# Modulation beside attention: turned columns kept in two PSUM banks until the last output stage, ScalarE's copies put behind the decays, and the opening's small tables loaded earlier

## What was changed

Four edits:

1. The turned columns of a group stay in its bank: each of a bank's 14 groups has its own columns behind the first 384 (`turned`: six further on per pair of groups). A group no longer waits for the bias of the group two before, but for ScalarE's copy of that group (`mod_took`).
2. `dve_bias` is called once, at the end of the last output stage. It waits for all 28 turns, adds the biases in four instructions (two for the groups of one unit, two for 13 groups each) and forms the three gains. The 28 additions and three gains between other work go.
3. In the attention ScalarE copies group n-2 behind the decays of level n, not ahead of them.
4. In the opening the four tables are loaded behind the first 12 of the 16 modulation units, ahead of the last four and of the ring's six.

```diff
-            for u in range(MOD_FIRST):
+            def load(u):
                 sp.dma_start(ring[:, u, :], a.w_mod[0][u]).then_inc(landed[u], 16)
-            for u in range(RING):
-                load_unit(k, sp, u)
+
+            for u in range(12):
+                load(u)
             for dst, src in ((k.both[:, :, :], a.both), (k.fox_b[:, :], a.fox_b),
                              (k.gdn_ab[:, :], a.gdn_ab), (k.alpha[:, :], a.gla_w_alpha2_2[0])):
                 sp.dma_start(dst, src).then_inc(s.tables, 16)
+            for u in range(12, MOD_FIRST):
+                load(u)
+            for u in range(RING):
+                load_unit(k, sp, u)
             sp.wait_ge(s.tables, 16 * 4)
...
+    def turned(self, g, n):
+
+        at = 3 * P + 6 * (g // 2)
+        return self.k.bank[self.banks[g % 2]][:, at:at + 2 * n]
+
     def pe_group(self, pe, g):
 
         k, (u0, n) = self.k, self.groups[g]
         if g >= 2:
-            pe.wait_ge(k.mod_biased, g - 1)
+            pe.wait_ge(k.mod_took, g - 1)
...
-            last = pe.matmul(k.bank[self.banks[g % 2]][:, 3 * P + 2 * i:3 * P + 2 * i + 2], self.rows[:, g % 2, i * P:(i + 1) * P], k.const("fold"),
-                             start=True, stop=True)
+            last = pe.matmul(self.turned(g, n)[:, 2 * i:2 * i + 2], self.rows[:, g % 2, i * P:(i + 1) * P], k.const("fold"), start=True, stop=True)
...
-    def dve_bias(self, dve, g):
-        k, (u0, n) = self.k, self.groups[g]
-        m = u0 - self.first + MOD_FIRST
-        dve.wait_ge(k.mod_turned, g + 1)
-        bias = k.small("b_mod")[:, m:m + n].unsqueeze(2).broadcast_to([P, n, 2])
+    def dve_bias(self, dve):
+        k = self.k
+        dve.wait_ge(k.mod_turned, len(self.groups))
         mods = k.mods[:, :, :, :].rearrange("p l c q -> p (l c) q")
-        dve.tensor_tensor(mods[:, m:m + n, :], k.bank[self.banks[g % 2]][:, 3 * P:3 * P + 2 * n].rearrange("p (c q) -> p c q", q=2),
-                          bias, ALU.add).then_inc(k.mod_biased, 1)
-        for l, which, end in ((0, 1, 39), (1, 0, 63), (1, 1, 87)):
-            if m <= end < m + n:
-                dve.wait_ge(k.mod_biased, g + 1)
-                gain_of(k, dve, l, which)
+        bias = k.small("b_mod")
+        ends, pairs = (0, len(self.groups) - 1), (len(self.groups) - 2) // 2
+        for g in ends:
+            m = self.groups[g][0] - self.first + MOD_FIRST
+            dve.tensor_tensor(mods[:, m, :], self.turned(g, 1), bias[:, m:m + 1].broadcast_to([P, 2]), ALU.add)
+        inner = slice(MOD_FIRST + 1, MOD_FIRST + 1 + 6 * pairs)
+        for half in range(2):
+            at = 3 * P + 6 * half
...
+            turned = k.bank[self.banks[1 - half]][:, at:at + 6 * pairs].rearrange("p (j six q) -> p j six q", six=3, q=2)
+            last = dve.tensor_tensor(part, turned, by, ALU.add)
+        last.then_inc(k.mod_biased, 1)
+        dve.wait_ge(k.mod_biased, 1)
+        for l, which in ((0, 1), (1, 0), (1, 1)):
+            gain_of(k, dve, l, which)
...
             for n, m in enumerate(levels):
-                if mod and n >= 2:
-                    mod.act_take(act, share[n - 2])
                 if m == 0:
                     continue
...
+                if mod and n >= 2:
+                    mod.act_take(act, share[n - 2])
...
-                if mod and n >= 3:
-                    mod.dve_bias(dve, share[n - 3])
             take(levels[NS - 1])
-            if mod:
-                for g in share[NS - 3:]:
-                    mod.dve_bias(dve, g)
...
             dve.tensor_tensor(out, rstd[:, :].rearrange("p (h t) -> p h t", h=HG_HEADS), gate, ALU.mult)
-            for g in late:
-                mod.dve_bias(dve, g)
+            if mod and from_state:
+                mod.dve_bias(dve)
```

More of the change, by code:

```diff
@@ L764, in pe_turn @@
     def pe_turn(self, pe, g):
-        k, n = self.k, self.groups[g][1]
+        k, (u0, n) = self.k, self.groups[g]
         pe.wait_ge(k.mod_took, g + 1)
         for i in range(n):
-            last = pe.matmul(k.bank[self.banks[g % 2]][:, 3 * P + 2 * i:3 * P + 2 * i + 2], self.rows[:, g % 2, i * P:(i + 1) * P], k.const("fold"),
-                             start=True, stop=True)
+            last = pe.matmul(self.turned(g, n)[:, 2 * i:2 * i + 2], self.rows[:, g % 2, i * P:(i + 1) * P], k.const("fold"), start=True, stop=True)
         last.then_inc(k.mod_turned, 1)
@@ L778, in act_take @@
         act.copy(self.rows[:, g % 2, 0:n * P], k.bank[self.banks[g % 2]][:, 0:n * P]).then_inc(k.mod_took, 1)
-    def dve_bias(self, dve, g):
-        k, (u0, n) = self.k, self.groups[g]
-        m = u0 - self.first + MOD_FIRST
-        dve.wait_ge(k.mod_turned, g + 1)
-        bias = k.small("b_mod")[:, m:m + n].unsqueeze(2).broadcast_to([P, n, 2])
-        mods = k.mods[:, :, :, :].rearrange("p l c q -> p (l c) q")
-        dve.tensor_tensor(mods[:, m:m + n, :], k.bank[self.banks[g % 2]][:, 3 * P:3 * P + 2 * n].rearrange("p (c q) -> p c q", q=2),
-                          bias, ALU.add).then_inc(k.mod_biased, 1)
-        for l, which, end in ((0, 1, 39), (1, 0, 63), (1, 1, 87)):
-            if m <= end < m + n:
-                dve.wait_ge(k.mod_biased, g + 1)
-                gain_of(k, dve, l, which)
+    def dve_bias(self, dve):
+        k = self.k
+        dve.wait_ge(k.mod_turned, len(self.groups))
+        mods = k.mods[:, :, :, :].rearrange("p l c q -> p (l c) q")
+        bias = k.small("b_mod")
[6 more added lines that the diff above has]
+            at = 3 * P + 6 * half
+            own = slice(3 * half, 3 * half + 3)
+            part = mods[:, inner, :].rearrange("p (j six) q -> p j six q", six=6)[:, :, own, :]
+            by = bias[:, inner].rearrange("p (j six) -> p j six", six=6)[:, :, own].unsqueeze(3).broadcast_to([P, pairs, 3, 2])
+            turned = k.bank[self.banks[1 - half]][:, at:at + 6 * pairs].rearrange("p (j six q) -> p j six q", six=3, q=2)
[4 more added lines that the diff above has]
+            gain_of(k, dve, l, which)
 def both_ways(gain):
@@ L1110, in _ @@
                 last.then_inc(s.fed, 1)
-            for g in early:
-                mod.dve_bias(dve, g)
             dve.wait_ge(s.root, 1)
```

## What the kernel has to compute

```python
cond_x = jax.nn.silu(c)
cond_c = jax.nn.silu(c_ctx)
for l in range(DEPTH):                                  # 2 layers
    mod_x = (cond_x @ w_mod[l] + b_mod[l])[:, None, :]  # w_mod[l]: 1024 x 6144
    mod_c = (cond_c @ w_mod[l] + b_mod[l])[None, None, :]
    sh1x, sc1x, g1x, sh2x, sc2x, g2x = jnp.split(mod_x, N_MOD, axis=-1)
    ...
    hc = modulate(rms_norm(xc, norm1_g[l]), sh1c, sc1c)
    yc, s_f, s_b = token_mixer(hc, w_in[l], w_out[l], conv_w[l], lbf, lbb, zero_state, zero_state, seq_conv)
    xc = xc + g1c * yc
    ...

def gla_chunk(q, k, v, logf, s0):
    b = jnp.cumsum(logf, axis=2)
    diff = b[:, :, :, None] - b[:, :, None, :]
    decay = jnp.where(mask, jnp.exp(jnp.where(mask, diff, 0.0)), 0.0)
    att = jnp.einsum('bnthk,bntshk,bnshk->bnhts', q, decay, k)
    o_intra = jnp.einsum('bnhts,bnshv->bnthv', att, v)
```

## Where the time went without the edit

| | us |
|---|---|
| median of 3 runs | 4619.26 (4613.15 to 4621.56) |
| the profiled execution | 4619.19 |
| its span in the profile | 4617.4 |
| PE busy | 3837.1 (83%) |
| DVE busy | 2823.6 (61%) |
| ACT busy | 1873.8 (41%) |
| POOL busy | 961.4 (21%) |
| mean granted TensorE clock | 0.964 of full speed |

### Profiler output for the unedited kernel

One profiled execution on the slowest core, in us unless ns is written; L12 is line 12 of the kernel. 1 busy time (PEld: TensorE's weight loads), 2 busy tenths in 40 slices (PEclk: granted clock), 3 DMA queues, 4 the chain that ended last, 5 costly groups with the idle time before them and its releaser, 6 DMA issues. The chain is left out here.

```text
span 4617.4 us, 59006 instructions
## 1 busy us (share of the span) xinstructions
PE 3837.1 (83%) x21515; PEld 2775.0 (60%) x21515; DVE 2823.6 (61%) x5963; ACT 1873.8 (41%) x4420; POOL 961.4 (21%) x910
## 2 busy tenths in 40 slices
PE   7955887777777777796877777799999998999999
PEld 5833763233223222386832222489988997998899
DVE  4533556676666666566666666566566675564665
ACT  5333323333333333364433333355344454444553
POOL 0012114444344434303144444000010001000000
PEclk9977999999999999998999999999999999999999
DMA  5243359999999999830699999534543551254355
GB/s 199 82 168 138 123 211 421 421 419 417 416 414 411 416 418 416 332 119 29 214 421 421 421 418 414 193 101 147 165 137 105 165 160 56 70 170 148 100 161 151
DMA packets 205746, 1143.78 MB, mean 248 GB/s; under 512 B 24064, under 2 KB 25600, under 8 KB 106640
## 3 DMA queue, kind: packets, MB, share of 16 engines
q0 software_dynamic: 110592, 805.36, 42.2%
q1 hardware_dynamic: 94864, 334.65, 22.8%
HBM read 1138.87 MB, written 1.05 MB: 247 GB/s over the span
## 5 line engine op out<-in xcount | busy, mean ns | idle before, releaser
L1556 PE MATMUL bank<-rows,diag 128*128 128x512 f32 x2304 | 1075.7, 611 | 373.2 <-ACT diag L1615 373.2
L442 PE MATMUL bank<-x_high,w_high 128*128 128x272 f32 (+3 forms) x3464 | 1062.7, 307 | 11.0 <-DVE w_low L512 7.2
L442 PE MATMUL bank<-x_high,w_low 128*128 128x272 f32 (+3 forms) x3464 | 1047.2, 302 | 0.0
L442 PE MATMUL bank<-x_low,w_high 128*128 128x272 f32 (+3 forms) x3464 | 1044.7, 302 | 0.0
L1556 PEld LDWEIGHTS bank<-rows,diag 128*128 128x128 f32 x2304 | 420.2, 192 | 1021.8 <-ACT diag L1615 591.9
L1662 DVE CUSTOM_DVE_ANT_0 junk<-rows,hT 128x1024 f32<-128x1024 f32 x576 | 705.6, 1225 | 409.8 <-DMA rows<-in_peer_uv,expert 405.8
L469 ACT CAST w_high<-ring 128x1024 fp32r<-128x1024 f32 (+2 forms) x541 | 554.0, 1028 | 856.5 <-PE bank L442 816.2
L512 DVE TENSOR_TENSOR w_low<-ring,w_high 128x1024 fp32r<-128x1024 f32 (+2 forms) x541 | 647.2, 1199 | 347.2 <-ACT w_high L469 346.0
L1512 POOL DMA_INDIRECT rows<-in_peer_uv,expert x576 | 606.7, 1053 | 1099.6 <-PE bank L1556 798.7
L442 PEld LDWEIGHTS bank<-x_high,w_high 128*128 128x128 f32 (+1 forms) x3464 | 654.0, 189 | 40.9 <-DVE w_low L512 10.6
L442 PEld LDWEIGHTS bank<-x_low,w_high 128*128 128x128 f32 (+1 forms) x3464 | 654.7, 189 | 20.7
(11 more groups left out here) (427 smaller groups left out, 4370.4 us busy)
## 6 DMA issues: line engine op xcount, KB each, us to landing
ring<-in_w_gate_up SPq DMA_DIRECT2D x176, 512.0 KB, 3.6
ring<-in_w_mod SPq DMA_DIRECT2D x80, 512.0 KB, 4.6
ring<-in_w_in SPq DMA_DIRECT2D x64, 512.0 KB, 3.5
ring<-in_fox_w_in SPq DMA_DIRECT2D x64, 512.0 KB, 3.6
ring<-in_w_down SPq DMA_DIRECT2D x64, 512.0 KB, 3.5
ring<-in_peer_wq SPq DMA_DIRECT2D x32, 512.0 KB, 3.5
ring<-in_gdn_w_in SPq DMA_DIRECT2D x32, 512.0 KB, 3.6
ring<-in_w_down SPq DMA_DIRECT2D x32, 384.0 KB, 3.6
```

What stands on the lines that cost most here:

```text
L442: last = pe.matmul(k.bank[c % outs_banks][0:m, 0:nt], w[:, slot, cols], xx[:, t, t0:t0 + nt], start=(t == 0 and n_pass == 0), stop=(t == K ...
L1556: last = pe.matmul(k.bank[2 * (i % 2) + half][:, :], diag[:, n % 4, :], slot(n)[:, D + half * 512:D + (half + 1) * 512], start=(e == 0), s ...
```

## A guess before measuring

No engine is full; a ring of waits through the bias sets the attention stages' length. 4619.2 - 71.0 (attention) + 1.0 (loads) - 1.9 (opening) = 4547.3, forecast 4547 us; range 4538 to 4558, with the two near rivals 4531 to 4571.

## Measured

New time over old: 0.985, so faster.

The changed kernel takes 4548.99 us (median; 4543.65 to 4549.63) against 4619.31 us of the kernel before on the same chip (4613.15 to 4621.56): a ratio of 0.985, 95% interval 0.983 to 0.986. It is 70 us faster; 4547 was forecast. The profiled execution took 4543.65 us, the fastest of its four (the others took 4548.91 to 4549.63), with a span of 4541.9.

A forecast was written before the change was run, and what follows sets the result against it.

The forecast's parts named there:

- The ring: Attention stages: group, copy, decays, factors and bias wait on each other without overlap; TensorE waited 80.8 us for bias additions.
- The chain of 60.5 us: Each modulated attention stage, summed step by step: 60.5 us instead of 95.5 and 96.5; bounds 56 and 70.
- Loads towards the next stage, +1.0: Behind the attention stages: groups 7 and 8 move closer, their loads may queue; 1.0 us for both together (0 to 3).
- Edit 2 at no cost: End of the last output stage: late biases take 1.5 us on VectorE, hidden by TensorE's fills; cost 0.
- Edit 4, -1.9: Opening: the wait for the last table goes, the next stage starts at 40.7 us; -1.9 us, bounds -3.0 and 0.
- the end moves to 40.0: Opening: its last work ends at 40.0 instead of 38.59 us, as the last four units come 1.4 us later.
- Every burst cold: Rival, attention stages: TensorE still waits between bursts and runs slow; stages of 70 us, total 4566; chance 0.12.
- Copies that do not hold: Rival, attention stages: ScalarE's copies find their groups done; stages of 54 us, total 4534; chance 0.14.
- Another wait: Rival, attention stages: a hidden wait, say for loads, takes the bias's place; time 4610 to 4619 us; chance 0.05.
- slower: Rival, attention stages: late loads delay groups and the next level's scores behind them; about 4631 us; chance 0.03.
- GpSimd beside VectorE: Attention stages: the two lock each other out; a meeting at level 64's factors would add about 2 us per stage.
- a microsecond before them: Attention stages: GpSimd ends its level 8 a microsecond before the factors of level 64, so they do not meet.

The follow-up runs named there:

- e_order: Kernel before with only ScalarE's copies moved behind the decays in the attention; groups still wait for the bias: 4560.87 us.
- e_took: Changed kernel, but ScalarE's copy of group n-2 still stands ahead of the decays of level n: 4565.1 us.
- e_early_bias: Kernel before with one VectorE statement moved: the bias of group n-3 stands ahead of the factors of level n, not behind them: 4570.27 us.
- v_t1: Changed kernel with ScalarE's copy of group 1 moved behind the decays of level 64: 4544.68 us.
- e_open: Kernel before with only the opening's tables loaded behind the first 12 modulation units: 4623.08 us (one run).
- v_fill28: Changed kernel with 28 unused fill matmuls of 128 columns ahead of the scores of level 32 in each attention stage: 4545.55 us.
- v_t14: Changed kernel with ScalarE's copies of groups 1 and 4 moved behind the decays of levels 64 and 32: 4536.15 us.
- v_t14_fill: v_t14 with eight fill matmuls of 128 columns between the scores of level 8 and turn 4: 4534.61 us.
- v_fill: Changed kernel with 14 unused fill matmuls of 128 columns ahead of the scores of level 32 in both attention stages: 4550.54 us.

## Afterwards

### Why the prediction was right, and where its sizes were off

**The ring.** Right. The bias wait vanished, the hold of groups 1 and 4 is what remained, and e_order, e_took and e_early_bias show that each link cut frees about 23 to 29 us per stage. Of the two holds, that of group 1 is worth little by itself: with it gone (v_t1), VectorE's own work and its meeting with GpSimd hold the scores of 64 nearly as long.

**The chain of 60.5 us.** The sum was right, its terms less so. Measured in us:

| term | forecast | attention 1 | attention 2 |
|---|---|---|---|
| start to factors of 128 | 9.7 | 9.6 | 9.6 |
| scores of 128 and group 1 | 5.2 | 5.1 | 3.5 |
| decays of 64 | 7.7 | 7.7 | 7.8 |
| factors of 64 | 2.5 | 2.5 | 3.4 |
| scores of 64, turn, group 4 | 3.9 | 3.3 | 5.2 |
| decays of 32, factors | 16.2 | 16.2 | 16.2 |
| tail | 12.4 | 13.9 | 10.9 |
| two copies | 1.0 | 1.0 | 1.0 |
| handovers | 1.5 | 0.4 | 0.3 |
| last turn to next stage | 0.4 | 0.3 | 0.3 |
| sum | 60.5 | 60.0 | 58.1 |

The tail was mis-sized on both sides, 13.9 and 10.9, since its rate is not fixed; 12.4 came to the mean of the two by luck. In attention 1 its 1.5 us too few were made up by handovers that took 1.1 less and by scores of 64 at the fast rate, behind 2.62 us of idle time. In attention 2 the same scores ran fast behind 2.65 us, but the turn and the group behind them did not (1.44 and 2.79).

**Loads towards the next stage, +1.0.** Outputs 2 became 0.84 longer: its groups there waited 2.04 and 1.74 us for loads, and the second started 5.96 us after the stage did, against 4.40 in before; behind it the first products on `att` and `values` started 11.89 us after the stage did, against 11.04. The states stage, where I had a small loss, became 2.25 shorter. In before the stage had a wait for a load in its middle (3.23 us, at 337.57) with a group at 2.79 and 5.39 us for the state matmuls behind it; in after the waits of 1.35 and 1.97 lie at its start, beside ScalarE's decays and VectorE's product with them, and those matmuls took 3.84. I had not looked at what a better placed load would do there. The two stages came to -1.4 together, outside the forecast's 0 to 3. Within the attention stages, where the forecast had every load hidden, two groups waited for loads, for 0.67 and 0.20 us.

**Edit 2 at no cost.** Right: 0.9 us of VectorE inside 6.26 us of fills. The additions of 78 columns took 0.2 each (0.38 for the two), between the bounds and near the 0.25 taken.

**Edit 4, -1.9.** Right in this run (-1.88), with luck in the rate: e_open shows that the step "the end moves to 40.0" holds only while the last turns run fast. I should have given the lower rate of those turns its own end: with 1.58 us more for them (3.58 against 2.00), the gain is 0.3.

**The rivals.** "Every burst cold" fell: stages at a granted clock of 0.86 and 0.82. The Trainium skill, TensorE: Matmul & The Clock Gate, section "HAM oscillation — how this bites in real kernels", describes a kernel in which every wait for a load starts the next burst slow. This trace agrees for some waits only. The waits of 2.62 and 2.24 us in attention 1 were followed by fast scores (1.15 at 250.62, 2.05 at 260.71), that of 1.95 at the head by 2.73, and those of 6.00 and 7.53 us ahead of the scores of 32 by 3.78 and 3.46; v_fill28 shows that filling the longest wait takes the slow burst behind it away. "Copies that do not hold" was not this kernel, but v_t14 brings it about by moving the copies: forecast at 54 us per stage and 4534, measured at 53.1, 52.9 and 4536.15. "Another wait" and "slower" fell: the six waits of groups for loads come to 8.0 us, the longest 2.04.

**GpSimd beside VectorE.** In attention 1 the factors of 64 did not meet it: GpSimd ended its level 8 at 247.5, they began at 248.07 and each half ran in 1.29. In attention 2 GpSimd ended at 348.35 and they began at 347.35, so the step "a microsecond before them" failed there and cost 0.9 us. The factors of level 8 met it in both (2.88 and 2.18 in attention 1), in the shadow of the decays of 32, at no cost. The Trainium skill's rule in SBUF — State Buffer, section "Who interferes with whom", agrees in sign with all of these. In the kernel after it is worth 0.9 us; in v_t1 and v_t14, whose decays of 64 come earlier, the meeting at the factors of 64 costs 2.7 us in attention 1 (5.15 instead of 2.50), near the 2 us that the prediction set for it.

### What to carry to other kernels

When engines pass work round in a ring, price a small instruction by what it stands behind on its queue, not by its own time: 0.17 us of addition held 80.8 us of TensorE, and moving it ahead of a waiting instruction gave two thirds of all that the change gave. Two cuts in one ring do not add up (28.7 + 28.0 alone, 35.5 together), so follow the chain once more with both made. Then look at who stands ahead of the longest remaining run of one engine (here two copies ahead of the decays) and put it behind, at all such places at once: the first copy alone brought the last scores 0.9 and 0.1 us forward, both brought them 4.0 and 4.3. Before you start an engine's work earlier, look at what will then run beside it. And give every burst behind an idle stretch two durations in the sum, or test it with fills as long as the idle time.

### What I had not expected of the hardware

- The rate behind an idle stretch is not a function of the last wait alone. The scores of level 8 took 2.05 us behind 2.25 us of idle time in v_t14 (259.72), but 3.48 us behind 2.25 us in v_t14_fill (261.19), with the same list of work ahead of them. Behind waits of 2.62 and 2.65 us the scores of 64 took 1.15 us in both stages of after, but group 4 behind them took 1.50 in the one and 2.79 in the other. The same code in two stages of one run gave tails of 13.9 and 10.9 us. What tells these apart in advance is left open.
- The last turns of the opening ran at a granted clock of 0.50 in e_open, e_took, v_t1 and v_t14_fill and at 0.96 to 1.00 in the kernel after, v_t14 and v_fill28, with the same code.
- A pair of 128x512 products with both inputs in SBUF took 1.29 us alone and 2.1 to 3.0 us beside GpSimd (2.12 at 232.46 in after, 3.00 at 245.70 in v_t1).
- A fill matmul of 128 columns took 0.24 us where TensorE was at the fast rate (3.39 us for 14, at a granted clock of 1.00 in v_fill), and 0.42 where it was mostly at the lower one (6.26 us for 15, at 0.55, at the end of outputs 2 in after).
